# Later expert weights as 2 MB transfers into ten whole-matrix places

## The diff under test

The later quads' matrices are loaded whole, 16 KB in each partition, into ten places: the six ring tiles, the spare, rv, rg and x. The table PLACES gives each of the twelve matrices its place; the last up matrix (number 7, APART) is still loaded as two halves, into qk and the table, and the last down matrix takes the place of the first gate matrix. A whole matrix has one semaphore, and TensorE waits for it ahead of the stage's first half. The first quad's units change homes, so that both units of a place are freed together. The last quad's down matrices keep halves and, for the second, pieces of 512 KB. The next layer's first three projection tiles no longer wait for the halves of the last quad one by one.

```diff
@@ -64,20 +64,25 @@
 
 
 RAW, HIGH = 3, 2
-assert RAW + HIGH + 1 == RING and 6 * QUAD % UNITS == 0
-
-
-
-
-EARLY = [(0, "spare0", "rg0"), (1, "spare1", "rg0"), (2, "rv1", "dsa0"), (21, "table", "ret00"),
-         (15, "rg0", "out1"), (16, "qk0", "out1")]
-FIRST = [(3, 2, "mid"), (4, 3, ""), (11, 8, ""), (12, 9, ""), (17, "rg1", ""), (7, 4, "out00"),
-         (8, 6, ""), (18, "rv0", "rv"), (5, 0, "out10"), (13, 10, ""), (9, 5, "out01"), (10, 7, ""),
-         (6, 1, "out11"), (14, 11, ""), (19, "x1", "x1"), (20, "x0", "x0"), (22, "spare0", "half0"),
-         (23, "spare1", "")]
+assert RAW + HIGH + 1 == RING
+
+
+
+
+EARLY = [(10, "spare0", "rg0"), (11, "spare1", "rg0"), (16, "rv1", "dsa0"), (1, "table", "ret00"),
+         (18, "rg0", "out1"), (0, "qk0", "out1")]
+FIRST = [(2, 8, "mid"), (3, 9, ""), (6, 2, ""), (7, 3, ""), (19, "rg1", ""), (8, 4, "out00"),
+         (12, 6, ""), (17, "rv0", "rv"), (4, 0, "out10"), (14, 10, ""), (9, 5, "out01"), (13, 7, ""),
+         (5, 1, "out11"), (15, 11, ""), (20, "x1", "x1"), (21, "x0", "x0"), (22, "qk0", "half0"),
+         (23, "table", "")]
 FIRST_HOME = {u: home for u, home, _ in EARLY + FIRST}
 OUTSIDE = ["rg0", "rg1", "qk0", "rv0", "rv1", "x0", "x1", "spare0", "spare1", "table"]
 assert sorted(FIRST_HOME) == list(range(6 * QUAD))
+
+
+
+PLACES = [4, 0, 1, 2, "spare", 3, 5, None, "rv", "rg", "x", 4]
+APART = 2 * QUAD - 1
 
 
 
@@ -269,7 +274,12 @@
                      rv0=rv_flat[:, 0:UNIT], rv1=rv_flat[:, UNIT:], x0=x_xT[:, 0:UNIT],
                      x1=x_xT[:, UNIT:], spare0=spare[:, 0:UNIT], spare1=spare[:, UNIT:],
                      table=tab[:, 0:UNIT])
-        later_quad = [ring_unit[u % UNITS] for u in range(6 * QUAD)]
+        wide = dict(rg=rg_flat, rv=rv_flat, x=x_xT[:, :], spare=spare[:, :])
+        places = [None if v is None else wide[v] if v in wide else ring[:, v, :] for v in PLACES]
+        apart = [homes["qk0"], homes["table"]]
+        matrix_half = [(u // (2 * QUAD) * QUAD + u % QUAD, u // QUAD % 2) for u in range(6 * QUAD)]
+        later_quad = [apart[half] if m == APART else places[m][:, half * UNIT:(half + 1) * UNIT]
+                      for m, half in matrix_half]
 
         ytok = qk_flat[:, 2048:3072]
         msig = qk_flat[:, 3072:3584]
@@ -309,7 +319,7 @@
         x_high_ready = [sem(f"x_high_ready{l}") for l in range(DEPTH)]
         start_high = [sem(f"start_high{l}") for l in range(DEPTH)]
         start_half_in = sem("start_half_in")
-        last_in = sem("last_in")
+        last_in = [sem(f"last_in{n}") for n in range(2)]
         table_free = sem("table_free")
         outside_in = {name: sem(f"{name}_in") for name in OUTSIDE}
         mid_free, rv_free = sem("mid_free"), sem("rv_free")
@@ -318,7 +328,10 @@
         att_ready, ret_ready = sem("att_ready"), sem("ret_ready")
         summed, merged_split = sem("summed"), sem("merged_split")
         router_in = sem("router_in")
-        later_in = [unit_in[u % UNITS] for u in range(6 * QUAD)]
+        place_in = {v: sem(f"place_in_{v}") for v in dict.fromkeys(PLACES) if v is not None}
+        apart_in = [outside_in["qk0"], outside_in["table"]]
+        later_in = [apart_in[half] if m == APART else None if half else place_in[PLACES[m]]
+                    for m, half in matrix_half]
         first_quad = [homes[v] if v in homes else ring_unit[v]
                       for _, v in sorted(FIRST_HOME.items())]
         first_in = [outside_in[v] if v in homes else unit_in[v]
@@ -400,37 +413,53 @@
             def at(v, l):
                 return v[bass.ds(l, 1)].rearrange("a p k n -> p (a k) n")
 
-            def load(e, u, tiles, landed):
-                stage, half, n = u // (2 * QUAD), u // QUAD % 2, u % QUAD
+            def unit(e, u):
+
+                v = (gate_v, up_v, down_v)[u // (2 * QUAD)][bass.ds(e + u % QUAD, 1)]
+                half = u // QUAD % 2
+                return v[:, :, half * UNIT:(half + 1) * UNIT].rearrange("a p n -> p (a n)")
+
+            def load_first(e, u):
+                sp.dma_start(first_quad[u], unit(e, u)).then_inc(first_in[u], 16)
+
+            def load(e, stage, n):
+                if stage * QUAD + n == APART:
+                    for u in (stage * 2 * QUAD + n, (stage * 2 + 1) * QUAD + n):
+                        sp.dma_start(later_quad[u], unit(e, u)).then_inc(later_in[u], 16)
+                    return
                 v = (gate_v, up_v, down_v)[stage][bass.ds(e + n, 1)]
-                sp.dma_start(tiles[u],
-                             v[:, :, half * UNIT:(half + 1) * UNIT].rearrange("a p n -> p (a n)")
-                             ).then_inc(landed[u], 16)
+                sp.dma_start(places[stage * QUAD + n], v.rearrange("a p n -> p (a n)")
+                             ).then_inc(place_in[PLACES[stage * QUAD + n]], 16)
+
+            def used(*halves):
+                for n in halves:
+                    sp.wait_ge(half_used[n], 1).then_inc(half_used[n], -1)
 
             def load_table(c):
 
                 sp.dma_start(tab[:, 0:c], tables[:, 0:c]).then_inc(table_in, 16)
 
-            def load_last_down():
+            def load_last_down(e):
 
                 j = UNIT // 2
-                for part, landed in ((0, None), (1, last_in)):
+                for n in range(QUAD):
+                    if n == QUAD - 1:
+                        used(0, 1)
+                    u = 4 * QUAD + n
+                    sp.dma_start(later_quad[u], unit(e, u)).then_inc(later_in[u], 16)
+                for part in range(2):
                     for n in range(QUAD):
-                        u = 5 * QUAD + n
-                        v = down_v[bass.ds(l * NE + NE - QUAD + n, 1)]
+                        v = down_v[bass.ds(e + n, 1)]
                         to = UNIT + part * j
-                        sp.dma_start(later_quad[u][:, part * j:(part + 1) * j],
+                        sp.dma_start(later_quad[5 * QUAD + n][:, part * j:(part + 1) * j],
                                      v[:, :, to:to + j].rearrange("a p n -> p (a n)")
-                                     ).then_inc(later_in[u] if landed is None else landed, 16)
+                                     ).then_inc(last_in[part], 16)
 
             for t in range(TT):
                 sp.dma_start(x[:, t, :], x_in[0, t * P:(t + 1) * P, :]).then_inc(row_in[t], 16)
             for l in range(DEPTH):
                 for name, i in STREAM.items():
 
-                    if i in (0, 2, RAW):
-                        n = 3 + (0, 2, RAW).index(i)
-                        sp.wait_ge(half_used[n], 1).then_inc(half_used[n], -1)
                     if i >= RAW:
                         sp.wait_ge(tile_used, 1).then_inc(tile_used, -1)
                     if i < len(IN_TILES):
@@ -452,13 +481,14 @@
                     else:
                         sp.dma_start(slot(i % RAW, w), src).then_inc(tile_in[i % RAW], 16)
                     if i == 2 and l > 0:
+                        used(2, 3, 4, 5)
                         load_table(MIXER_TAB)
 
                     for u, home, at_tile in EARLY:
                         if at_tile == name:
                             if home == "table":
                                 sp.wait_ge(table_free, 1).then_inc(table_free, -1)
-                            load(l * NE, u, first_quad, first_in)
+                            load_first(l * NE, u)
 
                 frees = dict(mid=mid_free, rv=rv_free, x0=x0_free, x1=x1_free,
                              half0=half_used[0],
@@ -467,30 +497,45 @@
                 for u, home, free in FIRST:
                     if free:
                         sp.wait_ge(frees[free], 1).then_inc(frees[free], -1)
-                    load(l * NE, u, first_quad, first_in)
-                for u in range(6 * QUAD):
-                    if u % QUAD == 0:
-                        n = (1, 2, 3, 0, 1, 2)[u // QUAD]
-                        if u == 3 * QUAD:
-                            sp.wait_ge(half_used[4], 1).then_inc(half_used[4], -1)
-                            sp.wait_ge(half_used[5], 1).then_inc(half_used[5], -1)
-                        sp.wait_ge(half_used[n], 1).then_inc(half_used[n], -1)
-                    load(l * NE + QUAD, u, later_quad, later_in)
+                    load_first(l * NE, u)
+                e = l * NE + QUAD
+                load(e, 0, 0)
+                used(1)
+                load(e, 0, 1)
+                load(e, 0, 2)
+                used(2)
+                load(e, 0, 3)
+                load(e, 1, 0)
+                used(3)
+                load(e, 1, 1)
+                load(e, 1, 2)
+                used(4, 5)
+                load(e, 1, 3)
+                load(e, 2, 0)
+                load(e, 2, 1)
+                load(e, 2, 2)
+                used(0, 1)
+                load(e, 2, 3)
                 sp.wait_ge(npass_sp, 1).then_inc(npass_sp, -1)
                 passes = sp.value_load(npass[0:1, 0:1], min_val=1, max_val=SEQ // SLOTS)
+
```

(40 more changed lines are left out.)

## The computation

```python
def layer(x):
    h = layer_norm(ALPHA * x + hybrid_mixer(x, w_in, w_ret_o, w_dsa_o, w_out))
    return layer_norm(ALPHA * h + hierarchical_moe(h, ...))
# hierarchical_moe: top-1 group of 4, then top-2 of its 8 experts, for 256 tokens
def expert_block(xb, e):           # D_MODEL 1024, EXPERT_FF 512, float32
    return (silu(xb @ w_gate[e]) * (xb @ w_up[e])) @ w_down[e]
```

## The kernel as it stood

| | |
|---|---|
| median of 3 runs | 1649.38 us (1646.77 to 1649.67) |
| the profiled execution's own time | 1648.64 us |
| its span | 1646.6 us |
| TensorE busy | 1317.1 us (80%) |
| VectorE, ScalarE busy | 621.1 us (38%), 380.1 us (23%) |
| moved by DMA | 528.74 MB, mean 321 GB/s over the span |
| DMA packets | 117525; under 2 KB 12240, under 8 KB 69072 |
| mean granted TensorE clock | 0.901 |

### One profiled run, no edit

One profiled execution on the slowest core, in us unless ns is written; L12 is line 12 of the kernel. 1 busy time (PEld: TensorE's weight loads), 2 busy tenths in 40 slices (PEclk: granted clock), 3 DMA queues, 4 the chain that ended last, 5 costly groups with the idle time before them and its releaser, 6 DMA issues. The chain is left out here.

```text
span 1646.6 us, 21358 instructions
## 1 busy us (share of the span) xinstructions
PE 1317.1 (80%) x8502; PEld 870.1 (53%) x8502; DVE 621.1 (38%) x1049; ACT 380.1 (23%) x423; POOL 0.2 (0%) x4
## 2 busy tenths in 40 slices
PE   8999999998656756665699999999986566656755
PEld 7998789984212212221288987899832122212211
DVE  5788586664100100100277876765530000100102
ACT  4334634322000001000143356433220010000000
POOL 0000000000000000000000000000000000000000
PEclk9999999999878878877899999999998788788788
DMA  8455346599999999999944454375999999999995
GB/s 296 160 198 199 109 154 242 198 377 420 421 421 422 422 422 422 422 422 422 405 178 164 154 204 154 127 262 192 409 415 421 422 422 421 422 422 422 421 421 237
DMA packets 117525, 528.74 MB, mean 321 GB/s; under 512 B 7760, under 2 KB 12240, under 8 KB 69072
## 3 DMA queue, kind: packets, MB, share of 16 engines
q1 hardware_dynamic: 115584, 523.11, 79.3%
q10 hardware_dynamic: 1872, 4.66, 0.7%
HBM read 526.69 MB, written 1.05 MB: 321 GB/s over the span
## 5 line engine op out<-in xcount | busy, mean ns | idle before, releaser
L866 PE MATMUL psum<-ring,aqT 128*32 128x512 f32 x1984 | 333.5, 820 | 248.7 <-PEq L854 176.6
L866 PEld LDWEIGHTS psum<-ring,aqT 128*32 128x32 f32 x1984 | 88.5, 144 | 486.7 <-issue 486.7
L1467 DVE TENSOR_TENSOR w_low<-ring,w_high 128x2048 fp32r<-128x2048 f32 (+2 forms) x108 | 239.8, 2260 | 70.0 <-DVEq L1466 68.6
L1068 ACT ACTIVATE w_high<-ring 128x2048 fp32r<-128x2048 f32 (+2 forms) x108 | 198.6, 1887 | 193.6 <-ACTq L1065 179.5
L1685 DVE TENSOR_TENSOR qk<-psum,qk 128x512 f32<-128x512 f32 x16 | 11.1, 692 | 453.8 <-DVEq L1684 453.8
L617 PE MATMUL psum<-x_high,w_high 128*128 128x256 f32 x512 | 146.8, 287 | 0.0
L617 PE MATMUL psum<-x_high,w_low 128*128 128x256 f32 x512 | 143.3, 280 | 0.0
L617 PE MATMUL psum<-x_low,w_high 128*128 128x256 f32 x512 | 143.2, 280 | 0.0
L545 PE MATMUL psum<-w_high,x_high 128*128 128x512 f32 (+2 forms) x352 | 137.8, 391 | 3.7 <-PEq L525 3.7
L545 PE MATMUL psum<-w_high,x_low 128*128 128x512 f32 (+2 forms) x352 | 136.3, 387 | 0.0
L545 PE MATMUL psum<-w_low,x_high 128*128 128x512 f32 (+2 forms) x352 | 135.7, 385 | 0.0
(11 more groups left out here) (231 smaller groups left out, 1708.0 us busy)
## 6 DMA issues: line engine op xcount, KB each, us to landing
ring<-in_w_up_dram SPq DMA_DIRECT2D x126, 1024.0 KB, 19.6
ring<-in_w_gate_dram SPq DMA_DIRECT2D x122, 1024.0 KB, 17.6
ring<-in_w_down_dram SPq DMA_DIRECT2D x104, 1024.0 KB, 20.0
ring<-in_w_in_dram SPq DMA_DIRECT2D x34, 2048.0 KB, 7.9
ring<-in_w_ret_o_dram SPq DMA_DIRECT2D x8, 2048.0 KB, 8.9
ring<-in_w_dsa_o_dram SPq DMA_DIRECT2D x4, 2048.0 KB, 7.9
ring<-in_w_out_dram SPq DMA_DIRECT2D x4, 2048.0 KB, 7.8
ring<-in_w_down_dram SPq DMA_DIRECT2D x16, 512.0 KB, 17.2
```

Source lines behind the costliest of these rows:

```text
L866: mm = nc.tensor.matmul(bank[s, :], lhs[:, c, s], w[:, k, n * NB:(n + 1) * NB], start=(c == 0), stop=(c == chunks - 1))
L1068: nc.scalar.activation(half_tile(high, to, w, b), half_tile(ring, i % RAW, w, b), ACT.Copy).then_inc(high_ready, 1)
L1467: V.tensor_tensor(half_tile(low, i % RAW, w, b), half_tile(ring, i % RAW, w, b), half_tile(high, of, w, b).bitcast(f32), ALU.subtract).the ...
```

## Timing with the edit

The edit saved 0.71% of the run time.

The changed kernel takes 1637.7 us (median, 1636.1 to 1640.8) where the kernel before took 1649.39: a ratio of 0.9929, 95% interval 0.9918 to 0.9941, so 0.7% faster, 11.7 us.

What follows compares the result with a forecast made beforehand. The prediction took weight transfers, with engines already at full share, to bound the later quads; 1.2% of 835 us from longer rows is 10 us, so 1649.4 - 10 = 1640 us, range 1630 to 1654.

Steps and rivals of the forecast that it cites:

- weights bound the later quads: Later quads: the kernel waits for weights, transfer engines at a share of 1.01 and 422 GB/s, TensorE busy 17.88 of 30 us.
- further prefetch by itself buys nothing: Later quads: freed space does not limit this stretch, so extra prefetch gains nothing; only the transfer rate can.
- 10 us from a gain of 1.2%: Later quads, both layers: 352 MB take 835 us at 422 GB/s; rows of 16 KB instead of 8 KB save 1.2%.
- a fit that said 2.8%: Weight rows: 92 ns for 2 KB and 314 for 8 KB give 18 ns fixed, so 16 KB reaches 430 GB/s, +2.8%.
- transfers with rows of 4 KB that seemed to say almost nothing: Closing down pieces: 2.1 MB per 5.02 us, about 418 GB/s, so most of the fixed cost seems gone by 4 KB.
- the next place comes free some 7.5 us after the down matrices land: Later quads: two groups of 3.64 us release the next place while three queued gate matrices last 15 us; no stall.
- the rival that the prediction named: Longer idle gaps keep TensorE's clock low; queue dry by about 2 us in 12 quads, about 1670 us; slower 0.19.
- the last quad's up stage ends about 3 us later: Last quad: up ends perhaps 3 us after 1613.7, harmless since the closing piece starts at 1628.45 when its data arrives.

## Review

### Why the prediction held, and which terms were off

The change made the kernel 11.7 us faster, 0.7%. The main cause is the length of the rows: a packet of 16 KB takes 613 ns where two of 8 KB take 626, and in the expert stages the transfer engines, busy all the time before and after, move 427 instead of 422 GB/s. With the ten places kept and only the rows cut back to 8 KB, the kernel took 1648.3 us, 0.9994 of the kernel before. With rows of 16 KB in transfers of 1 MB, on alternate partitions, it took 1640.3; with rows of 8 KB for four of eleven matrices and 2 MB a transfer it took 1641.2. The traces say it more sharply. From the start of the first quad's down stage to that of the last closing piece (the last 512 KB of each expert's down matrix), both layers together, they show 828.46 us before, 828.46 with short rows in the ten places, 818.48 after, 818.28 with long rows in 1 MB transfers and 821.49 with four matrices back on short rows. So it is the rows, and neither the places alone nor the number of transfers.

**What bounds it.** The prediction said that weights bound the later quads and that further prefetch by itself buys nothing, since the engines' share was already 1.01. That held: the share is still 1.01, and the kernel with the ten places and short rows gained nothing.

**The rate.** The prediction took 10 us from a gain of 1.2%, an estimate between a fit that said 2.8% and transfers with rows of 4 KB that seemed to say almost nothing. The two readings behind it were both off. The fit divided bandwidth by busy share, which gives the mean packet: 92 ns for 2 KB, and from it 18 ns fixed for each row (and 37 ns per KB by its own two points, where the text says 36). But nine in ten of the 2 KB packets in that stretch took 84 ns, and a few slow ones, the slowest hundredth over 300 ns, made the mean. The median packets take 84, 160, 313 and 613 ns for 2, 4, 8 and 16 KB, so one row takes 7 to 13 ns less than two of half its length. And rows of 4 KB were not free of that cost: 160 ns for 4 KB is 40 ns per KB against 38.3 at 16 KB. The prediction read 418 GB/s for them from the starts of two matmul groups; the packets show 512 rows of 4 KB, 2.1 MB, begun within 5.12 us, 410 GB/s. The two errors went opposite ways, and that the estimate between them landed is in part luck: quads come 0.80 us closer, 59.63 to 58.84 us, 1.3%.

**The sum.** 14 later quads at 0.80 us are 11.2 us. The traces show 5.0 us in each layer from the first quad's down stage to the last closing piece, 10.0 together. Taken from quad to quad by the moment at which the last down matrices have landed, the ten steps from the first to the sixth later quad give 8.3 of them; the first later quad and the last one of each layer give 1.7, all four together. The last quad keeps short rows for its down matrices, a third of its bytes; why the first gains less was not tested. The rest of the measured 11.7 us has no shown cause: the profiled executions differ by another 1.6 us at the very end, where TensorE's closing group ran in 1.95 us at a granted clock of 1.00 instead of 3.03 us at 0.62. That is not the rows: from the last closing piece to the end the kernel with the ten places and short rows took 16.5 us, as the changed kernel did, and the one with long rows in 1 MB transfers took 18.4. The packets' median times alone would promise more than 1.3%: 13 ns of 626 for eleven of twelve matrices is 1.9%. The difference lies in how far the records of successive packets overlap on an engine: over 330 us of the first expert stage they add up to 1.0136 of the 16 engines' time before and 1.0068 after. Packet time for each byte fell by 1.9%, the overlap took back 0.7%, and 1.3% is left.

**The bunched work.** The prediction said that the next place comes free some 7.5 us after the down matrices land, against 15 us of queued gate matrices. It took 9.1 us in a quad of the first layer (512.61 to 521.74): the step was undersized, since TensorE began this stage at 1.06 us a matmul, with a granted clock of 0.51 in its first 2 us, and came to 0.59 only after 3.8 us. This is the rival that the prediction named, the lower clock after longer idle time: over 330 us the granted clock fell from 0.82 to 0.80. It cost nothing, because the queue outlasts it: the share stays at 1.01, and with the same bunched work and short rows the two expert stretches took 828.46 us, as before the change. How close it is to costing shows with the same whole matrices in the six ring tiles alone: two queued matrices instead of three do not outlast a stage's work, the share falls to 0.90, 371 GB/s, and the kernel takes 1769.7 us, 7% slower. So the ten places are not the gain, but they are what lets TensorE wait for 8 MB at a time.

**The end.** It was forecast that the last quad's up stage ends about 3 us later, without effect. The delay was oversized: the stage ended 14.8 us ahead of the last closing piece before and 13.7 after, and the transposes of the hidden rows that follow it went from 13.3 us to 11.8. So 1.1 to 1.5 us of slack went, and that piece still waited 2.25 us for its data.

The Trainium skill, "DMA: Bandwidth & Descriptors", section "Where 436 GB/s comes from", gives 435 GB/s as the ceiling of the 16 ports. The packets agree: the second 8 KB of a row take 300 ns, 27.3 GB/s an engine, 437 for 16. By that figure 427 GB/s is 98% of the ceiling, and an estimate of what still longer rows could give is at most 2%.

### What to carry to other kernels

Where the transfer engines are busy throughout, look at the packets by size and not at the waits: some 13 ns saved of 626 made a row of twice the length worth 1.3% of a quad. Price the fixed cost from the median of the packets' own durations; bandwidth over busy share, which is their mean, gave 18 ns for it. Before merging transfers, count what is still queued when the larger stage releases its space; here three matrices of 4.9 us outlasted 9 to 10 us of work and two did not, which is the difference between 0.7% faster and 7% slower.

### What the runs showed of the hardware

A transfer's partitions decided its rate here far more than its size. Matrices loaded as two transfers of 1 MB with rows of 16 KB ran at 221 to 320 GB/s in the first expert stage (a packet 1094 ns in the mean) when each transfer took 64 neighbouring partitions, and at 428 GB/s (616 ns) when they took the even and the odd ones; one transfer of 2 MB ran at 427.

The rate of a full queue rose with the row: 410 GB/s with rows of 4 KB (5.12 us at the end of the kernel before), 422 with 8 KB and 427 with 16 KB (330 us of the first expert stage, before and after).

In an up stage of the changed kernel that began at 490.21 us, after 7.26 us of idle time, TensorE's matmuls took 1.06 us each at first and 0.59 us from 495.86 on. The stretches of 5 us show the granted clock at its lower level (0.50, 1.2 GHz) in the first and nearly at the upper one (2.4 GHz) in the second:

```profile
490.00:495.00 5.00, 4.79 (x24) 1.38 (x28) 0.00 (x0) 0.00 (x0) 0.00 (x0) 0.50 1.02 433
495.00:500.00 5.00, 5.00 (x45) 1.47 (x38) 0.00 (x0) 0.00 (x0) 0.00 (x0) 0.94 1.01 429
```
